# The mixer's memory, the order of the first weight loads, and the place of the expert scatter in a one-core decoder step

## The chip, the cores and the metric

The kernel runs on one core of a Trainium2 chip. The time is the device time of one launch in microseconds; lower is better. Engines are named by their usual names: TensorE (PE), VectorE (DVE), ScalarE (ACT), GpSimd (POOL) and SyncE (SP), whose queue issues nearly all DMAs.

## The reference

One layer of a decoder is computed in float32 for 256 prompt tokens and 8 sequences of 8 sample tokens, 320 tokens of width 1024. Two recurrent mixers share one input projection: a gated delta rule with 4 heads and a state of 128 x 128 each, and an mLSTM with 4 heads and a state of 64 x 128 each. The 8 sample sequences bring their states (`state_gdn`, `state_mlstm_c`, `state_mlstm_n`, `state_mlstm_m`) and all new states are outputs. Then comes a mixture of experts, which takes most of the time:

```python
logits = (xt @ router_w + router_b)
top_val, top_idx = lax.top_k(logits, TOP_K)          # 4 of 32
gates = jax.nn.softmax(top_val, axis=-1)
...
hgu = xb @ w_gu[e] + b_gu[e]                         # 1024 -> 2048
gate = jnp.minimum(hgu[:, :D_FF], SWIGLU_LIMIT)
up = jnp.clip(hgu[:, D_FF:], -SWIGLU_LIMIT, SWIGLU_LIMIT)
act = (up + 1.0) * gate * jax.nn.sigmoid(SWIGLU_ALPHA * gate)
return act @ w_down[e] + b_down[e]                   # 1024 -> 1024
```

The weights of one expert are 8 MiB (`w_gu`) and 4 MiB (`w_down`). A gated per-layer embedding and a last RMSNorm follow.

## The kernel before

Everything is written out by hand: one program per engine, ordered by semaphores. Tokens are held in three tiles of 128, 128 and 64 rows (`X[:, t, :]`, t = 0, 1, 2; tile 2 has the sample tokens).

**The ring.** `ring` has 12 slots of 2048 floats per partition (1 MiB each). In the expert phase slots 0 to 7 hold the eight chunks of an expert's `w_gu`, slots 8 to 11 the four chunks of its `w_down`. `load_pair` (L258 to L262) fills two slots with one DMA of 2 MiB and adds to `w_full{c}`; TensorE adds to `w_used` after each chunk. Before that phase the same memory serves the mixers: slots 0 to 5 hold the convolution's input `xcf` (whose place the `strips` take later), `qkv`, the prompt states `Sp`, `Cp` and most of the sample state `S` (8 sequences x 4 heads of 128 x 128), and slots 6 and 7 the rest of `S` and `Cs`. Slots 8 to 11 hold the parts of `w_in` and `w_out`. The buffers `szo`, `qm`, `kp`, `va` and `lvl` have memory of their own, and the per-layer product `pw` (ScalarE's `ple_out`, L1472) reuses `szo` and `va`.

**SyncE's queue** (L290 to L402) is one list of DMAs and waits. From L330 on: store the prompt's states, then slots 0 to 3 of expert 0 (L341, after `wqS_ps` 2), the eight small stores of `m_s`, the per-layer inputs, the `gdn_s` store of 2 MiB (L351), slots 8 to 11 (L355), slots 4 and 5 once `gdn_s` is stored, `bdr`, the stores of `c_s` and `n_s` (L362, L364), a wait for `C_stored`, slots 6 and 7, and then the pairs of expert 1 as block 0 uses its chunks. After the routing tables a loop follows (L378) with, per block, four pairs of `w_gu` of the next block and two of `w_down` of this one.

**The expert loop.** Each block takes up to 64 tokens of one expert. There are at least 32 blocks. On TensorE (`expert`, L1141) block b is: eight `up_chunk`s (L1105) into banks 0 and 1; between them three parts of `scatter(b - 2)` (L1087), one each after chunks 1, 2 and 4, all through banks 5 and 6, so that each part waits until VectorE's `add_y` (L2089) has added the part before to `X`; after chunk 5 `gather(b + 1)` (L1063), after chunk 7 `turn_rows(b + 1)` (L1072); then `turn_select(b - 1)` (L1079, bank 2), the four `down_chunk`s of block b - 1 (L1116, bank 4), and `turn_hidden(b)` (L1127, banks 2 and 3). The first block (age 0) has no down part, and the second (age 1) no scatter. ScalarE copies what TensorE leaves in the banks (`take_rows` L1485, `take_hidden` L1489, `take_select` L1494, `take_y` L1498). VectorE (`expert`, L2129) makes the selection matrices (L2072, L2085), works on the hidden values (`hidden`, L2102 to L2127), adds to `X`, and writes `xg` (L2078), the operand of the next block's `up_chunk`s. VectorE also computes the routing tables (L2155 to L2170) while TensorE works on block 0.

Of the kernel before, what the change touches and what calls it, by code (L numbers as in the profile page):

```python
# [12 lines left out]
P = 128  # L13
# [43 lines left out]
def build(nc, a, o):  # L57
    with ExitStack() as ctx:
# [14 lines left out]
        szo = sb("szo", [P, 8, NTOK])  # L73
        qm = sb("qm", [P, H, NTOK])
        kp = sb("kp", [P, 2, NTOK])
        va = sb("va", [P, 3, H, DK + 1])
# [16 lines left out]
        lvl = sb("lvl", [P, 7, P])  # L93
# [50 lines left out]

        xcf = take(NCH * XC)
        xc = xcf.rearrange("p (c t) -> p c t", c=NCH)
        qkv = take(NCH * NTOK).rearrange("p (c t) -> p c t", c=NCH)
        Sp = take(H * DK).rearrange("p (h v) -> p h v", h=H)
        Cp = take(2 * (DK + 1)).rearrange("p (q v) -> p q v", q=2)
        S = take(NSEQ * H * DK).rearrange("p (s h v) -> p s h v", s=NSEQ, h=H)  # L150
        assert at >= 6 * SLOTW
        Cs = take(NSEQ * 2 * (DK + 1)).rearrange("p (s q v) -> p s q v", s=NSEQ, q=2)
# [83 lines left out]
        szf = szo[:, :, :].rearrange("p c t -> p (c t)")  # L236
        pw = [szf[:, 0:D], szf[:, D:2 * D], va[:, :, :, :].rearrange("p t h v -> p (t h v)")[:, 0:D]]
# [44 lines left out]
        LAST_ORDER = (2, 0, 1)  # L282
        ROUTED = {"larg": 1, "member": 2, "gates": 3, "tables": 4}
# [7 lines left out]
        def _(sp):  # L291
# [38 lines left out]

            sp.wait_ge(sem("Sp_done"), 2)
# [7 lines left out]
            sp.wait_ge(sem("p_stored"), 48)  # L339
            sp.wait_ge(sem("wqS_ps"), 2)  # L340
            for c in range(0, 4, 2):  # L341
                load_pair(sp, 0, c)
            sp.wait_ge(sem("mnew"), 3)
            for s in range(NSEQ):
                sp.dma_start(o["m_s"][0, s:s + 1, :], ms[LS * s:LS * s + 1, 2, MNEW, :]).then_inc(sem("out"), 16)
            sp.wait_ge(sem("mix"), 6)
            for t in range(3):
# [4 lines left out]
                .then_inc(sem("S_stored"), 16)  # L352
            sp.wait_ge(sem("x1_ps"), 5)
            for c in range(NGU, NCK, 2):
                load_pair(sp, 0, c)  # L355
            sp.wait_ge(sem("S_stored"), 16)
            for c in range(4, 6, 2):
                load_pair(sp, 0, c)
            sp.wait_ge(sem("lg_part"), 2)
            sp.dma_start(bdr, a["expert_b_down"].rearrange("o e n -> (o e) n")).then_inc(sem("bdr_in"), 16)  # L360
            sp.wait_ge(sem("Cs_done"), 3)
# [5 lines left out]
            sp.wait_ge(sem("C_stored"), 16)  # L367
            for c in range(6, 8, 2):
                load_pair(sp, 0, c)
            for c in range(0, NGU, 2):  # L370
                sp.wait_ge(sem("w_used"), used(0, c + 1))
                load_pair(sp, 1, c)
# [26 lines left out]
            for m in range(2):  # L399
                sp.wait_ge(sem("y_ready"), 3 + m)  # L400
                sp.dma_start(y_out[0][P:2 * P, 512 * m:512 * m + 512], X[:, 1, 512 * m:512 * m + 512]).then_inc(sem("out"), 16)
            sp.wait_ge(sem("out"), 16 * (2 + NSEQ + 4))  # L402
# [3 lines left out]
        def _(pool):  # L406
# [22 lines left out]
            fill(va[:, :, :, DK:DK + 1], 1.0)  # L429
            fill(qm[:], 0.0)  # L430
# [50 lines left out]
            fill(lvl[:], 0.0)  # L481
# [41 lines left out]
        def _(pe):  # L523
# [365 lines left out]
            def m_num(t):  # L889

                R = ROWS[t]
                pe.wait_ge(sem("sT"), t + 1)
                pe.wait_ge(sem("mnew"), t + 1)
                for h in range(H):
                    last = mm(PB[4 + 3 * (h // 2)][0:R, 129 * (h % 2):129 * (h % 2) + 129], M_ST[0:R, h, 0:R], va[0:R, t, h, :],
                              start=True, stop=True)
                last.then_inc(sem("num_ps"), 1)
# [10 lines left out]
            def m_update(t):  # L908

                pe.wait_ge(sem("nums"), t + 1)  # L910
                for q in range(2):
                    for hh in range(2):
                        last = mm(PB[4][:, 129 * q:129 * q + 129], M_KW[:, 2 * q + hh, :], va[:, t, 2 * q + hh, :],
                                  start=(hh == 0), stop=(hh == 1))
                last.then_inc(sem("dC_ps"), 1)
# [147 lines left out]
            def gather(b):  # L1063

                pe.wait_ge(sem("sel"), b + 1)
                for t in range(3):
                    for h in range(2):
                        last = mm(PB[7][SL * h:SL * h + SL, :], SEL[:, t, :], XS[:, t, 512 * h:512 * h + 512],  # L1068
                                  start=(t == 0), stop=(t == 2), skip_group_check=True)
                last.then_inc(sem("xrow_ps"), 1)  # L1070
# [8 lines left out]
            def turn_select(b):  # L1079

                pe.wait_ge(sem("selg"), b + 1)
                pe.wait_ge(sem("up"), b + 1)
                for t in range(3):
                    last = turn(PB[2][:, P * t:P * t + P], SELG[:, t, :, :].rearrange("p h s -> p (h s)"), ident[:, :])
                last.then_inc(sem("selT_ps"), 1)

            def scatter(b, t):  # L1087

                if t == 0:
                    pe.wait_ge(sem("selT"), b + 1)  # L1090
                    pe.wait_ge(sem("yS"), b + 1)
                if t < 2:
                    pe.wait_ge(sem("x2"), 6 * b + 2 * t + 1)
                for d in range(2 if t == 2 else 1):
                    for h in range(2):
                        r = (h + d) % 2
                        if t < 2:
                            last = mm(PB[5 + h][:, :], SELT[SL * h:SL * h + SL, P * t:P * t + P], yS[SL * h:SL * h + SL, :],  # L1098
                                      start=True, stop=True)
                        else:  # L1100
                            last = mm(PB[5 + h][64 * r:64 * r + 64, 0:256], SELT[SL * h:SL * h + SL, 256:320],  # L1101
                                      yS[SL * h:SL * h + SL, 256 * r:256 * r + 256], start=True, stop=True, skip_group_check=True)
                last.then_inc(sem("x2_ps"), 1)
# [23 lines left out]
            def turn_hidden(b):  # L1127

                pe.wait_ge(sem("hS"), b + 1)
                if not (type(b) is int and b == 0):  # L1130
                    pe.wait_ge(sem("selT"), b)
                for m in range(KD):
                    last = turn(PB[2 + m // 4][:, P * (m % 4):P * (m % 4) + P], hS[:, spread(m, 4)], ident[:, :])  # L1133
                last.then_inc(sem("hT_ps"), 1)
# [6 lines left out]
            def expert(b, age):  # L1141
                pe.wait_ge(sem("xg"), b + 1)
                for c in range(NGU):
                    if age >= 2 and c == 4:
                        pe.wait_ge(sem("x2"), 6 * (b - 2) + 5)
                    up_chunk(b, c)
                    if age == 0 and c == 2:
                        for t in range(3):
                            last = turn(PB[2][0:NE, OFF[t]:OFF[t] + ROWS[t]], gateb[0:ROWS[t], t, 0:NE], ident[0:ROWS[t], 0:ROWS[t]])
                        last.then_inc(sem("turned"), 1)  # L1150
                    if age >= 2 and c in (1, 2, 4):
                        scatter(b - 2, c // 2 if c > 1 else 0)
                    if c == 5:
                        gather(b + 1)
                    if c == 7:
                        turn_rows(b + 1)
                if age >= 1:
                    turn_select(b - 1)
                    down(b - 1)
                turn_hidden(b)  # L1160
# [42 lines left out]
            turn_select(last_b)  # L1203
# [40 lines left out]
        def _(act):  # L1244
# [48 lines left out]
            def proj_out(j):  # L1293
# [14 lines left out]
                elif name == "vb":  # L1308
                    R = ROWS[c]
                    last = A(va[0:R, c, :, 0:DK], src[0:R, :].rearrange("p (h v) -> p h v", h=H), ACT.Copy)  # L1310
# [168 lines left out]

            ple_out(0)  # L1480
# [13 lines left out]
            def take_select(b):  # L1494
                act.wait_ge(sem("selT_ps"), b + 1)
                A(SELT, PB[2][:, 0:3 * P], ACT.Copy).then_inc(sem("selT"), 1)
# [9 lines left out]
            def expert(b, age):  # L1506
# [7 lines left out]
                if age >= 1:  # L1514
                    take_select(b - 1)
                    take_y(b - 1)

# [9 lines left out]
            take_select(last_b)  # L1527
# [27 lines left out]
        def _(dve):  # L1555
# [368 lines left out]
            def m_spread(q):  # L1924

                for hh in range(2):
                    ins = V.tensor_tensor(vexp_m[2 * q + hh][:, :, :], bc(va[0:64, 2, 2 * q + hh, 0:DK], 1, 4), bc(inds4[:, :], 2, DK), ALU.mult)
# [161 lines left out]
            def add_y(b, t):  # L2089
                R = ROWS[t]  # L2090
                dve.wait_ge(sem("x2_ps"), 3 * b + t + 1)
                for h in range(2):
                    if t < 2:
                        dst = X[0:R, t, 512 * h:512 * h + 512]
                        ins = V.tensor_tensor(dst, dst, PB[5 + h][0:R, :], ALU.add)  # L2095
                    else:
                        for r in range(2):
                            dst = X[0:64, 2, 512 * h + 256 * r:512 * h + 256 * r + 256]
                            ins = V.tensor_tensor(dst, dst, PB[5 + h][64 * r:64 * r + 64, 0:256], ALU.add)  # L2099
# [29 lines left out]
            def expert(b, age):  # L2129
# [4 lines left out]
                if age >= 2:  # L2134
                    for t in range(3):
                        add_y(b - 2, t)
# [122 lines left out]
```

## Time and profile before

| | us |
|---|---|
| median of 3 runs | 1330.31 |
| lowest and highest run | 1326.93, 1332.0 |
| span of the profiled execution | 1324.3 |

The page gives no time for the profiled execution other than its span, which runs from its first to its last instruction. The profile shows three stretches: the mixers until about 334 us, the 32 blocks of the expert phase until about 1257 us, and the end (last block, per-layer embedding, last norm) until 1324.3 us. In the rows, x is the number of instructions, "idle before" the time that the engine stood idle ahead of a piece and what ended it, and PEclk the granted TensorE clock as a share of 2.4 GHz.

### The profile page before, as it was taken

Reading aid. Unit: us, or ns where it says so; the run is one execution under the profiler, and the core shown is the slowest. Engines: PE = TensorE matmul, PEld = TensorE weight load, DVE = VectorE, ACT = ScalarE, POOL = GpSimd, SP = SyncE. Lnnn points to the kernel's source line nnn. Section 1 sums busy time; section 2 is a strip of 40 time slices with the busy share of each in tenths; the row PEclk is TensorE's granted clock in tenths of the full one; section 3 lists DMA queues with packets and bytes.
Section 4 is the critical chain, followed back from the end, with each engine's and each line's share of the span. In section 5 each row is a group of like instructions: output and inputs, shape, how many; then the busy total and the mean of one; then the engine's idle time right before and its main releaser. Section 6 shows DMA issues by size and latency. Waiting matters only on the chain.

```text
span 1324.3 us, 17044 instructions
## 1 busy us (share of the span) xinstructions
PE 1271.7 (96%) x6270; PEld 541.0 (41%) x6270; DVE 522.5 (39%) x1148; ACT 211.3 (16%) x421; POOL 46.3 (3%) x104
## 2 busy tenths in 40 slices
PE   6999898889899999999999999999999999999997
PEld 4764687644333333333333333333333333333333
DVE  2683444755723333433333343333334333333233
ACT  2451102142101101100110100011011000110112
POOL 5100001100000000000000000000000000000000
PEclk9999999999999999999999999999999999999999
DMA  8431110147699999999999999999999999999941
GB/s 247 122 111 64 64 65 10 67 170 283 260 430 428 429 428 429 428 429 429 430 428 429 429 428 428 429 428 430 428 429 429 428 429 429 428 430 429 428 168 40
DMA packets 56517, 438.30 MB, mean 331 GB/s; under 512 B 12586, under 2 KB 19895, under 8 KB 31882
## 3 DMA queue, kind: packets, MB, share of 16 engines
q1 hardware_dynamic: 56368, 437.89, 79.8%
q8 instruction: 18, 0.29, 0.1%
q14 instruction: 9, 0.07, 0.0%
q10 hardware_dynamic: 122, 0.04, 0.0%
HBM read 432.89 MB, written 5.02 MB: 331 GB/s over the span
## 4 chain that ended last, share of the span: by engine, by line
PE 64%; DMA 30%; DVE 3%; issue 2%; ACT 1%; POOL 0%; SPq 0%; DVEq 0%; POOLq 0%; ACTq 0%
DMA ring<-in_expert_w_gu 29%; PE bank L1112 22%; PE bank L1123 9%; PE bank L589 8%; PE bank L1098 4%; PE bank L1068 3%; PE bank L765 2%; PE bank L587 2%; PE bank L1133 1%; PE bank L1221 1%; PE bank L674 1%; PE bank L686 1%; PE bank L1076 1%; PE bank L684 1%; PE bank L1101 1%
## 5 line engine op out<-in xcount | busy, mean ns | idle before, releaser
L1112 PE MATMUL bank<-ring,SC 128*64 128x512 f32 x2048 | 477.2, 600 | 8.3 <-DMA ring<-in_expert_w_gu 3.8
L1112 PEld LDWEIGHTS bank<-ring,SC 128*64 128x64 f32 x2048 | 136.5, 137 | 297.6 <-issue 250.1
L1123 PE MATMUL bank<-ring,SC 128*64 128x512 f32 x1024 | 226.8, 595 | 0.0
L2108 DVE TENSOR_TENSOR SC<-bank,bgu 128x256 f32<-128x256 f32 x128 | 48.2, 418 | 225.2 <-PE bank L1133 225.2
L1123 PEld LDWEIGHTS bank<-ring,SC 128*64 128x64 f32 x1024 | 70.6, 137 | 133.3 <-issue 123.8
L589 PE MATMUL bank<-xT,ring 128*128 128x320 f32 x384 | 113.0, 442 | 6.6 <-ACTq L1319 5.6
L2078 DVE TENSOR_TENSOR SC<-bank,gmoe 128x512 f32<-128x512 f32 x33 | 22.8, 692 | 220.2 <-PE bank L1076 220.2
L2095 DVE TENSOR_TENSOR X<-X,bank 128x512 f32<-128x512 f32 x120 | 76.9, 683 | 50.9 <-PE bank L1098 50.9
L1487 ACT ACTIVATE SC<-bank 128x512 f32<-128x512 f32 x33 | 19.7, 597 | 460.8 <-PE bank L1068 460.8
L1068 PE MATMUL bank<-XS,SC 128*64 128x512 f32 x396 | 90.6, 592 | 0.7 <-DVE SC L2072 0.7
L2099 DVE TENSOR_TENSOR X<-X,bank 64x256 f32<-64x256 f32 x120 | 50.1, 418 | 94.6 <-PE bank L1101 92.8
L589 PEld LDWEIGHTS bank<-xT,ring 128*128 128x128 f32 x384 | 71.0, 192 | 36.1 <-ACTq L1319 7.5
L1098 PE MATMUL bank<-SC 64*128 64x512 f32 x240 | 67.7, 641 | 0.0
L1068 PEld LDWEIGHTS bank<-XS,SC 128*64 128x64 f32 x396 | 28.4, 137 | 57.5 <-issue 56.0
L1500 ACT ACTIVATE SC<-bank 128x512 f32<-128x512 f32 x31 | 18.5, 597 | 202.7 <-PE bank L1123 202.7
L1133 PEld LDWEIGHTS bank<-ident,SC 128*128 128x128 f32 x256 | 33.4, 210 | 25.9 <-issue 25.2
L445 POOL TENSOR_TENSOR nst<-nst,mhalf 128x1 f32<-128x1 f32 (+1 forms) x12 | 6.4, 541 | 1037.8 <-DVE nst L1581 1017.5
L1133 PE MATMUL bank<-ident,SC 128*128 128x128 f32 x256 | 39.4, 297 | 0.5 <-ACT SC L1492 0.5
L1098 PEld LDWEIGHTS bank<-SC 64*128 64x128 f32 x240 | 18.1, 184 | 48.7 <-issue 24.3
L1491 ACT ACTIVATE SC<-bank 128x512 f32<-128x512 f32 x32 | 19.1, 597 | 95.1 <-PE bank L1112 95.1
L765 PE MATMUL bank<-ring,xT 128*128 128x512 f32 x64 | 30.4, 605 | 1.2 <-DVE X L1596 0.8
L1504 ACT ACTIVATE SC<-SC 128x512 f32<-128x512 f32 x32 | 20.2, 630 | 60.5 <-DVE SC L2116 60.5
(480 smaller groups left out, 1014.5 us busy)
## 6 DMA issues: line engine op xcount, KB each, us to landing
ring<-in_expert_w_gu SPq DMA_DIRECT2D x128, 2048.0 KB, 23.5
ring<-in_expert_w_down SPq DMA_DIRECT2D x64, 2048.0 KB, 23.8
ring<-in_w_in SPq DMA_DIRECT2D x7, 2048.0 KB, 7.9
ring<-in_w_out SPq DMA_DIRECT2D x2, 2048.0 KB, 8.4
ring<-in_ple_gate_w SPq DMA_DIRECT2D x4, 1024.0 KB, 14.8
out_gdn_s<-ring SPq DMA_DIRECT2D x1, 2048.0 KB, 9.4
X<-in_x_prompt SPq DMA_DIRECT2D x2, 512.0 KB, 5.9
SC<-in_ple_w SPq DMA_DIRECT2D x1, 1024.0 KB, 5.4
```

The source lines that it names most:

```text
L587: ins = mm(out[0:ROWS[c], :], xT[:, k, OFF[c]:OFF[c] + ROWS[c]], w[:, k, :], start=(k == 0), stop=(k == KD - 1))
L589: ins = mm(out[:, 0:NTOK], w[:, k, c * P:c * P + P], xT[:, k, :], start=(k == 0), stop=(k == KD - 1))
L765: ins = mm(PB[0][:, :], xT[:, k, OFF[t]:OFF[t] + P], wo[:, k, 512 * n:512 * n + 512], start=(k == 0), stop=(k == KD - 1))
L1068: last = mm(PB[7][SL * h:SL * h + SL, :], SEL[:, t, :], XS[:, t, 512 * h:512 * h + 512], start=(t == 0), stop=(t == 2), skip_group_check=True)
L1098: last = mm(PB[5 + h][:, :], SELT[SL * h:SL * h + SL, P * t:P * t + P], yS[SL * h:SL * h + SL, :], start=True, stop=True)
L1112: last = mm(PB[j][SL * h:SL * h + SL, :], xg[:, c % 4, c // 4, :], w[:, FF * h + 512 * j:FF * h + 512 * j + 512], start=(c == 0), stop=(c ...
L1123: last = mm(PB[4][SL * h:SL * h + SL, :], act_t[:, 2 * (c - NGU) + kk, :], w[:, D * kk + 512 * h:D * kk + 512 * h + 512], start=(c == NGU ...
L1133: last = turn(PB[2 + m // 4][:, P * (m % 4):P * (m % 4) + P], hS[:, spread(m, 4)], ident[:, :])
L2078: tell(V.tensor_tensor(xg, PB[7][:, :].rearrange("p (j h s) -> p j h s", j=4, h=2), bc(gmoe[:, :, :].rearrange("p h j -> p j h"), 3, SL), ...
L2095: ins = V.tensor_tensor(dst, dst, PB[5 + h][0:R, :], ALU.add)
L2099: ins = V.tensor_tensor(dst, dst, PB[5 + h][64 * r:64 * r + 64, 0:256], ALU.add)
L2108: ins = V.tensor_tensor(out[:, 4 * i:4 * i + 4, :], PB[2 + i][:, :].rearrange("p (k h s) -> p k h s", k=4, h=2)[:, :, h, :], bgu[:, c0 + 4 ...
```

## The change

1. **Memory.** The sample states `S` (as `Sf`) and `Cs` get memory of their own. `szo`, `qm`, `kp`, `va` and `lvl` move into the ring. Slots 0 and 1 now hold `qkv`; slots 2 and 3 hold `qm`, `kp`, `Sp`, `Cp` and two tiles of `va`; slots 4 to 7 hold `xcf`, `szo`, `lvl` and the third tile of `va`. `pw` reuses `Sf`, so `ple_out` on ScalarE first waits for the store of `gdn_s`.
2. **SyncE's queue.** The pairs of expert 0 are issued one by one, each after the last use of what its slots held. The pairs of expert 1 follow, and only then the stores `m_s`, `c_s` and `n_s`. No load waits for `C_stored` or `S_stored` any more.
3. **The expert block.** `scatter(b - 2)` runs in one place, after chunk 3, through six banks (5, 6, 3, 4, 2, 7), in the order of tiles 0, 2, 1. `turn_rows(b + 1)` and `turn_select(b - 1)` (now in bank 5) move behind the down chunks and stand ahead of `turn_hidden(b)`. The gather waits for the adds of tiles 0 and 2, the down chunks for all of them.

```diff
-        szo = sb("szo", [P, 8, NTOK])
-        qm = sb("qm", [P, H, NTOK])
-        kp = sb("kp", [P, 2, NTOK])
-        va = sb("va", [P, 3, H, DK + 1])
+        Sf = sb("Sf", [P, NSEQ * H * DK])
+        S = Sf[:, :].rearrange("p (s h v) -> p s h v", s=NSEQ, h=H)
+        Cs = sb("Cs", [P, NSEQ, 2, DK + 1])
...
-        pw = [szf[:, 0:D], szf[:, D:2 * D], va[:, :, :, :].rearrange("p t h v -> p (t h v)")[:, 0:D]]
+        pw = [Sf[:, D * t:D * t + D] for t in range(3)]
...
+        Y_ORDER = (0, 2, 1)
+        Y_BANKS = [(5, 6), (3, 4), (2, 7)]
...
+            sp.wait_ge(sem("wqS_ps"), 1)
+            sp.wait_ge(sem("strips"), 2)
+            load_pair(sp, 0, 0)
             sp.wait_ge(sem("Sp_done"), 2)
...
             sp.wait_ge(sem("p_stored"), 48)
+            sp.wait_ge(sem("kb_ps"), 3)
+            load_pair(sp, 0, 2)
             sp.wait_ge(sem("wqS_ps"), 2)
-            for c in range(0, 4, 2):
-                load_pair(sp, 0, c)
-            sp.wait_ge(sem("mnew"), 3)
-            for s in range(NSEQ):
-                sp.dma_start(o["m_s"][0, s:s + 1, :], ...)
+            load_pair(sp, 0, 4)
             sp.wait_ge(sem("mix"), 6)
...
             sp.wait_ge(sem("Ss_done"), H)
             sp.dma_start(o["gdn_s"].rearrange("o s h k v -> k (o s h) v"), S.rearrange("p s h v -> p (s h) v"))\
                 .then_inc(sem("S_stored"), 16)
+            sp.wait_ge(sem("vx"), H + 2)
+            load_pair(sp, 0, 6)
             sp.wait_ge(sem("x1_ps"), 5)
             for c in range(NGU, NCK, 2):
                 load_pair(sp, 0, c)
-            sp.wait_ge(sem("S_stored"), 16)
-            for c in range(4, 6, 2):
-                load_pair(sp, 0, c)
             sp.wait_ge(sem("lg_part"), 2)
             sp.dma_start(bdr, a["expert_b_down"].rearrange("o e n -> (o e) n")).then_inc(sem("bdr_in"), 16)
+            for c in range(0, NGU, 2):
+                sp.wait_ge(sem("w_used"), used(0, c + 1))
+                load_pair(sp, 1, c)
+            sp.wait_ge(sem("mnew"), 3)
+            for s in range(NSEQ):
+                sp.dma_start(o["m_s"][0, s:s + 1, :], ...)
             sp.wait_ge(sem("Cs_done"), 3)
...
-            sp.wait_ge(sem("C_stored"), 16)
-            for c in range(6, 8, 2):
-                load_pair(sp, 0, c)
-            for c in range(0, NGU, 2):
-                sp.wait_ge(sem("w_used"), used(0, c + 1))
-                load_pair(sp, 1, c)
             sp.wait_ge(sem("routed"), ROUTED["tables"])
...
+            sp.wait_ge(sem("C_stored"), 16)
+            sp.wait_ge(sem("S_stored"), 16)
             sp.wait_ge(sem("out"), 16 * (2 + NSEQ + 4))
...
-            fill(va[:, :, :, DK:DK + 1], 1.0)
-            fill(qm[:], 0.0)
+            for t in range(3):
+                fill(va[t][:, :, DK:DK + 1], 1.0)
+            fill(qm, 0.0)
...
-            def gather(b):
+            def gather(b, age=0):
                 pe.wait_ge(sem("sel"), b + 1)
+                if age >= 2:
+                    pe.wait_ge(sem("x2"), 6 * (b - 3) + 5)
...
-            def scatter(b, t):
...
+            def scatter(b):
+                pe.wait_ge(sem("selT"), b + 1)
+                pe.wait_ge(sem("yS"), b + 1)
+                pe.wait_ge(sem("up"), b + 2)
+                pe.wait_ge(sem("x2"), 6 * b + 1)
+                for t in Y_ORDER:
+                    for d in range(2 if t == 2 else 1):
+                        for h in range(2):
+                            r = (h + d) % 2
+                            out = PB[Y_BANKS[t][h]]
...
                 for c in range(NGU):
-                    if age >= 2 and c == 4:
-                        pe.wait_ge(sem("x2"), 6 * (b - 2) + 5)
                     up_chunk(b, c)
...
-                    if age >= 2 and c in (1, 2, 4):
-                        scatter(b - 2, c // 2 if c > 1 else 0)
+                    if age >= 2 and c == 3:
+                        scatter(b - 2)
                     if c == 5:
-                        gather(b + 1)
-                    if c == 7:
-                        turn_rows(b + 1)
+                        gather(b + 1, age)
+                if age >= 2:
+                    pe.wait_ge(sem("x2"), 6 * (b - 2) + 7)
                 if age >= 1:
-                    turn_select(b - 1)
                     down(b - 1)
+                turn_rows(b + 1)
+                if age >= 1:
+                    turn_select(b - 1, 5)
                 turn_hidden(b)
...
+            act.wait_ge(sem("S_stored"), 16)
             ple_out(0)
...
                 take_hidden(b)
                 if age >= 1:
-                    take_select(b - 1)
                     take_y(b - 1)
+                    take_select(b - 1, 5)
...
                 if age >= 2:
-                    for t in range(3):
+                    for t in Y_ORDER:
                         add_y(b - 2, t)
```

## Rows read from the trace of the kernel before

**Rows 1.** The page, its first line.

```profile
span 1324.3 us, 17044 instructions
```

**Rows 2.** Busy time of each engine, clock, DMA share and GB/s, a late stretch of the loop.

```profile
core 0: us, PE busy (x) PEld busy (x) DVE busy (x) ACT busy (x) POOL busy (x), PEclk, DMA share, GB/s
...
797.00:1238.00 441.00, 436.84 (x2089) 149.94 (x2089) 149.10 (x345) 49.59 (x90) 0.00 (x0) 1.00 1.01 429
```

**Rows 3.** The chain that ended last: start us, us, what.

```profile
797.51 24.28 DMA ring<-in_expert_w_gu
...
826.88 24.28 DMA ring<-in_expert_w_gu
...
1237.92 1.94 PE bank L1112 x8
```

**Rows 4.** The page's DMA issues: count, KB each, median us from issue to landing.

```profile
ring<-in_expert_w_gu SPq DMA_DIRECT2D x128, 2048.0 KB, 23.5
ring<-in_expert_w_down SPq DMA_DIRECT2D x64, 2048.0 KB, 23.8
...
out_gdn_s<-ring SPq DMA_DIRECT2D x1, 2048.0 KB, 9.4
...
out_c_s<-ring SPq DMA_DIRECT2D x1, 1024.0 KB, 16.8
```

**Rows 5.** SyncE's queue in order of time: start us, us, what it issues.

```profile
270.54 2.36 SPq L345 DMA_DIRECT2D out_m_s<-ms  x8
...
304.66 0.40 SPq L351 DMA_DIRECT2D out_gdn_s<-ring  x1
...
326.04 0.39 SPq L362 DMA_DIRECT2D out_c_s<-ring  x1
326.48 4.97 SPq L364 DMA_DIRECT2D out_n_s<-nrow  x1
342.88 32.99 SPq L262 DMA_DIRECT2D ring<-in_expert_w_gu  x9
```

**Rows 6.** TensorE in order of time, blocks 0 and 1.

```profile
334.27 5.37 PE L1112 MATMUL bank<-ring,SC 128*64 128x512 f32 x24 [0.99 <-DVE SC L2078]
...
350.69 5.10 PE L1112 MATMUL bank<-ring,SC 128*64 128x512 f32 x16 [2.68 <-DMA ring<-in_expert_w_gu]
...
365.70 3.65 PE L1112 MATMUL bank<-ring,SC 128*64 128x512 f32 x16 [0.47 <-DMA ring<-in_expert_w_gu]
```

**Rows 7.** TensorE in order of time, block 2 and the start of block 3.

```profile
384.47 3.65 PE L1112 MATMUL bank<-ring,SC 128*64 128x512 f32 x16
388.06 1.13 PE L1098 MATMUL bank<-SC 64*128 64x512 f32 x4
...
395.63 0.66 PE L1101 MATMUL bank<-SC 64*64 64x256 f32 x8
...
404.10 0.74 PE L1076 MATMUL bank<-ident,SC 128*128 128x128 f32 x4
...
405.10 7.09 PE L1123 MATMUL bank<-ring,SC 128*64 128x512 f32 x32
412.12 1.23 PE L1133 MATMUL bank<-ident,SC 128*128 128x128 f32 x8
413.28 3.65 PE L1112 MATMUL bank<-ring,SC 128*64 128x512 f32 x16
```

**Rows 8.** Busy times as in rows 2, around the stores and the first waits.

```profile
328.00:334.00 6.00, 3.94 (x18) 1.33 (x16) 2.28 (x9) 1.67 (x3) 0.00 (x0) 1.00 0.81 199
334.00:343.00 9.00, 8.72 (x41) 3.22 (x43) 8.45 (x19) 0.43 (x1) 0.00 (x0) 1.00 0.11 5
...
350.00:355.00 5.00, 4.31 (x14) 1.42 (x16) 3.75 (x8) 0.00 (x0) 0.00 (x0) 0.66 1.00 429
```

**Rows 9.** VectorE and ScalarE in order of time, each at single places.

```profile
353.76 0.19 DVE L2170 CAST etab<-etabf 128x56 int32<-128x56 f32 x1
...
404.88 0.69 DVE L2078 TENSOR_TENSOR SC<-bank,gmoe 128x512 f32<-128x512 f32 x1 [6.79 <-PE bank L1076]
...
319.07 0.60 ACT L1478 ACTIVATE szo<-bank 128x512 f32<-128x512 f32 x1 [4.23 <-PE bank L1034]
```

## What was predicted, before the changed kernel was seen

> **What bounds the kernel now.** I read the span first [rows 1], then the stretches of the expert loop [rows 2], then the chain of waits through it [rows 3], and last the issues of SyncE's queue beside TensorE's instructions, where the loop starts [rows 5, 6]. From 797 to 1238 us the DMA engines are full (share 1.01, 429 GB/s) while TensorE is also nearly full (436.84 of 441 us) [rows 2]. Which of the two limits? The chain answers: once a block it runs through a DMA of `expert_w_gu`, and these pieces start 29.37 us apart (797.51, 826.88) [rows 3]. A block needs 6 pairs (a pair is one load of two ring slots), so a pair costs 29.37/6 = 4.895 us; 2 MiB in that time is 428 GB/s, the rate of rows 2. TensorE, where it isn't held up, takes 384.47 to 413.28 = 28.81 us a block [rows 7]. So the DMA stream is the limit by 0.56 us a block, and TensorE only looks like one.
>
> A check of that. 128 + 64 loads are 192 pairs, so 32 blocks [rows 4]. TensorE waits for slots 4/5 of expert 1 until 365.70 [rows 6]. From there the stream brings 4 more pairs up to the same slots of expert 2, then 29 blocks of six: 365.70 + 4 x 4.895 + 29 x 29.37 = 1237.0. The last piece of the chain after a DMA starts at 1237.92 [rows 3]. The stream has no hole in between, so the end is: when the stream starts, plus what it must still carry, plus the 86.4 us from 1237.92 to 1324.3. Only the first, the second, or what is put into the stream can move the time.
>
> The start itself: the `c_s` store, issued at 326.04, lands 16.8 us later [rows 4, 5]; SyncE waits for it because the states lie in slots 6/7, and only at 342.88 come slots 6/7 of expert 0, and behind them in the same queue the pairs of expert 1. TensorE, which began block 0 at 334.27, waits until 350.69 for them [rows 6]. The DMA engines are idle in between (share 0.11 from 334 to 343) [rows 8].
>
> **The change, part by part.**
>
> *Early pairs.* All twelve slots of expert 0 can be full before 334: slots 0 to 5 are issued from the mixers on, slots 6/7 right behind the `gdn_s` store. So the one pair that stood at the head of the stream, 4.9 us, is gone. And expert 1's first pair no longer stands behind it: TensorE has used chunks 0 and 1 at 334.27 + 3.6 = 337.9, SyncE issues at about 338.1, and a lone pair lands 7.8 us after its issue (342.88 to 350.69) [rows 5, 6]: 345.9. TensorE frees a pair in 3.6 us, the DMA fills one in 4.9, so the four land up to 345.9 + 3 x 4.9 = 360.6. Before, slots 6/7 of expert 1 came at 365.70 + 4.9 = 370.6. That is 10.0 us gained at this point.
>
> *Stores in the stream.* `m_s`, `c_s` and `n_s` now stand behind expert 1's first four pairs, ahead of expert 2's. On SyncE they are 2.36 + 0.39 + 4.97 = 7.7 us of issuing [rows 5]: from 351.8 (block 0's last chunk used) to 359.6, so expert 2's first pair is issued at 360.0 and lands at 367.8 at the earliest. On the DMA engines they take S. Low end: 1 MiB at 429 GB/s, 2.4 us. From 328 to 334 the share is 0.81 of 6 us, mostly these two [rows 8]: 4.9, less 0.3 for the tail of `bdr`. High end: all of it until `c_s` landed, 328.2 to 342.8 = 14.6. I take 4.6, because from 334 to 343 the share is only 0.11 [rows 8]: the long landing is a few late packets, and the engines as a whole were free. The pair then lands at 360.6 + 4.6 + 4.9 = 370.1, against 370.6 + 4.9 = 375.5 before. **Gain 5.4 us**; with S low 375.5 - 367.9 = 7.6; with S high a loss of 4.6.
>
> "DMA: Bandwidth & Descriptors" of the Trainium skill (Anatomy of one DMA) says that a DMA's fixed time is mostly the receipt of its last write, which can be surprisingly long where the target is HBM. By that the 16.8 us are latency and not occupation; the same page (Queues, rings and completion order) has a later semaphore wait for every earlier write of its engine, which would delay expert 2's landing but not the data behind it. The trace's 0.11 agrees with the first; nothing here shows the second. By the first the sum stands; by the second too, as block 2 begins only about 381.
>
> *TensorE in the loop.* The 32 `down` matmuls and their change of kind take 7.02 us, 16 `up` matmuls 3.59 [rows 7]: 0.214 each and 0.16 for a change. The three scatters are 1.06 + 1.06 + 0.59 us; in one place they save two changes and some of their filling, 0.45. Transposes now 1.0 and 1.16 us; side by side they save one change and one filling, 0.3. The block goes from 28.81 to about 28.05. The stream hides all of it: **nothing**, with a cover of 29.37 - 28.05 = 1.3 us a block; beyond it 0.1 us a block would cost 3 us. New waits: the gather wants two of three adds done; it comes 3.4 us behind the scatters, and the adds before it are 1.3 + 1.7 us, overlapping them. Rows are turned last but two: VectorE starts 0.78 us after that turn starts and takes 0.69 [rows 7, 9], so `xg` is ready at about 1.6, the next block begins at 2.05 us. Both fit.
>
> *Block 1.* It may start once the tables are written (353.95) and `xg` taken, 0.69 us [rows 9]: about 354.9, before 358.14 (block 0's turns stood behind the DMA). Not on the path, but TensorE has more lead, about 13 us over expert 2's first pair.
>
> *Tail.* In the last blocks the wait shifts from slots 4/5 to slots 10/11, as the scatter and turns no longer lie ahead of the `down` chunks. The turns of rows and selection, 1.0 us less 0.16, now come after it: **+0.8 us**.
>
> *The rest.* ScalarE waits for the `gdn_s` store before `ple_out`: issued at 304.66, landing 9.4 us later, 314.1, against a start at 319.07 [rows 4, 5, 9]; cost nothing. Two more small memsets on GpSimd lie in the wait for the inputs. The mixer buffers in the ring keep their instructions. SyncE's earlier waits are for work that its next store needs anyway or that is done by then. I price these at zero, 1 us either way.
>
> **Sum.** -5.4 + 0.8 = -4.6 us on the span: 1319.7. The page gives no other time of the profiled execution; the median of the runs is 6.0 us above its span, and I carry that over: **1325.7 us**. By the bounds of S: 1330.3 - 7.6 + 0.8 = 1323.5, and 1330.3 + 4.6 + 0.8 = 1335.7.
>
> **The rivals.**
> - *The stores hold the stream (slower).* If a DMA engine that carries the late packets of `c_s` and `n_s` does nothing else until they are done, every later pair is late by it, for good: 1335.7. The gain is 10.0 - S - 0.8, so it decides from S = 9.2 on. For: 16.8 us to landing, an idle-looking stretch that is not quite idle. Against: a share of 0.11. Chance 0.15.
> - *Nothing reaches the end.* Something ahead of 334 is later (early pairs against a store or `wo`), or the stream is refilled as late as before: 1329 to 1332. For: two of the three edits are off the path. Against: 9 us of empty DMA engines. Chance 0.12.
> - *TensorE's clock falls after the joined turns (slower).* It was at 0.66 from 350 to 355, after 2.68 us of idling, and 16 matmuls took 5.10 instead of 3.65 us [rows 6, 8]. If 2.05 us of turns did the same in each block, at 1.2 GHz they would take twice as long and the next matmuls 1.45 more: 28.05 + 3.5 = 31.55, 2.2 over the stream, 30 times: 1390. Against: the turns of rows 7 are followed by full speed. "TensorE: Matmul & The Clock Gate" (Part 4) says that transposes don't count as busy for the clock; the trace shows no such fall after 1.16 us of them. Chance 0.03.
> - *More than counted.* S hidden in a pause, and TensorE's 0.75 us in the last blocks kept: 1321. Chance 0.10.
>
> **How the numbers follow.** The forecast has 0.60, with its own range of 1323 to 1328. About 0.5% is what a measurement can tell from no change: under 1323.7 or over 1337.0. The runs lie 5 us apart, so a fifth or more of the forecast's chance falls under 1323.7: with the last rival that makes 0.28 faster. Slower by more needs the clock, or the stores with a high run: 0.08. The rest is 0.64. The range takes in both ends of S and 2 us of repeat: 1320.5 to 1336.
>
> **What would show it.** In the profile after: no wait of TensorE in block 0 or for slots 6/7; expert 1's first issue at 338; DMA share of 1.0 from 340 on but for the stores; expert 2's first pair landed near 370; blocks of 28.05, then from about the twelfth on 29.37; the last DMA wait near 1247, at slots 10/11. Wrong: a period that isn't 29.37, a block 1 that starts later than 356, or a second dip of the DMA rate after 360.

## The result, and the profile after

The changed kernel takes **1334.03 us** (median of 20 runs, 1329.14 to 1340.69) against 1329.49 us before (20 runs, 1325.2 to 1333.0). The ratio is 1.0044, with a 95% interval of 1.003 to 1.0058: slower, by less than 1%. I had forecast 1325.7 us and faster. The time lies in the stated range, but on the wrong side of no change, at the rival "the stores hold the stream" (1335.7, chance 0.15).

The page of the changed kernel, its first line and its line of bytes per second in 40 slices:

```profile
span 1328.3 us, 17017 instructions
...
GB/s 245 126 107 64 64 64 22 118 169 257 285 337 428 428 429 427 429 428 429 428 429 428 428 429 428 429 428 429 428 429 428 429 429 428 428 428 430 428 160 40
```

The span is 4.0 us longer than before [rows 1]. The twelfth slice (365 to 398 us) is at 337 GB/s, where the stream should have been full since 340. SyncE's queue in order of time (start us, us, what it issues) shows what was put in:

```profile
303.95 0.40 SPq L358 DMA_DIRECT2D out_gdn_s<-Sf  x1
305.15 4.63 SPq L266 DMA_DIRECT2D ring<-in_expert_w_gu  x1
309.82 1.88 SPq L266 DMA_DIRECT2D ring<-in_expert_w_down  x2
...
337.23 13.85 SPq L266 DMA_DIRECT2D ring<-in_expert_w_gu  x4
351.12 2.35 SPq L372 DMA_DIRECT2D out_m_s<-ms  x8
353.51 0.40 SPq L374 DMA_DIRECT2D out_c_s<-Cs  x1
353.97 7.09 SPq L376 DMA_DIRECT2D out_n_s<-nrow  x1
363.45 1.69 SPq L266 DMA_DIRECT2D ring<-in_expert_w_gu  x3
```

The early pairs do what was forecast: expert 1's first pair is issued at 337.2 instead of behind 342.9 [rows 5]. Expert 2's first pair is issued at 363.45. The busy times of five stretches of the changed kernel (columns as in rows 2):

```profile
328.00:336.00 8.00, 5.99 (x28) 2.42 (x30) 4.16 (x16) 1.67 (x3) 0.00 (x0) 1.00 0.01 3
336.00:358.00 22.00, 20.61 (x101) 7.74 (x99) 20.95 (x36) 4.02 (x6) 0.00 (x0) 1.00 0.90 356
358.00:363.00 5.00, 5.00 (x26) 1.64 (x24) 1.20 (x4) 0.00 (x0) 0.00 (x0) 1.00 1.06 322
363.00:372.50 9.50, 9.50 (x46) 3.16 (x44) 0.00 (x0) 1.68 (x3) 0.00 (x0) 1.00 0.78 48
...
400.00:1240.00 840.00, 817.63 (x3977) 287.82 (x3975) 284.00 (x659) 98.02 (x173) 0.00 (x0) 1.00 1.01 429
```

From 363 to 372.5 us the DMA share is 0.78 and 48 GB/s are moved; I call this stretch the hole. In the kernel before the share was 0.11 with 5 GB/s after the stores [rows 8]: now there are loads behind the stores, issued from 363.45 on, and they hardly move. The share is no measure of work here, for it goes over 1 while little is moved:

```profile
364.00:366.00 2.00, 2.00 (x12) 0.65 (x10) 0.00 (x0) 0.00 (x0) 0.00 (x0) 1.00 0.38 0
366.00:368.00 2.00, 2.00 (x12) 0.72 (x10) 0.00 (x0) 0.60 (x1) 0.00 (x0) 1.00 1.62 115
```

TensorE in order of time, blocks 0 to 2:

```profile
333.54 5.37 PE L1123 MATMUL bank<-ring,SC 128*64 128x512 f32 x24 [0.99 <-DVE SC L2090]
...
354.00 10.52 PE L1123 MATMUL bank<-ring,SC 128*64 128x512 f32 x48 [0.88 <-DVE SC L2090]
...
379.78 3.65 PE L1123 MATMUL bank<-ring,SC 128*64 128x512 f32 x16 [0.41 <-DMA ring<-in_expert_w_gu]
384.66 3.65 PE L1123 MATMUL bank<-ring,SC 128*64 128x512 f32 x16 [1.23 <-DMA ring<-in_expert_w_gu]
```

Block 0 runs through, block 1 starts at 354.0 instead of 358.1, and block 2 waits for expert 2's first pair until 379.8; that pair I had put at 370.1. All lead is gone at once, and the chain of waits runs through the DMA from here to the end, 29.35 us a block:

```profile
408.08 25.48 DMA ring<-in_expert_w_down
433.60 3.68 PE bank L1134 x16
437.43 25.49 DMA ring<-in_expert_w_down
...
1230.27 25.49 DMA ring<-in_expert_w_down
1255.80 3.65 PE bank L1134 x16
```

**A measure for the experiments.** The runs of every kernel here spread over 8 us or more, and the traces show why: in some of them TensorE's granted clock falls in the mixers, with and without the change. The windows from 310 to 330 us of the changed kernel, and then of experiment 2, there with two earlier ones:

```profile
310.00:320.00 10.00, 10.00 (x74) 4.96 (x71) 4.20 (x12) 4.59 (x6) 1.09 (x2) 1.00 1.01 381
320.00:330.00 10.00, 9.36 (x43) 4.52 (x43) 6.78 (x31) 1.96 (x4) 0.00 (x0) 1.00 0.78 326
```

```profile
220.00:230.00 10.00, 7.52 (x26) 5.07 (x25) 2.33 (x10) 2.52 (x4) 2.14 (x2) 0.83 0.00 0
260.00:270.00 10.00, 7.78 (x147) 5.61 (x150) 2.74 (x10) 0.52 (x2) 0.00 (x0) 0.84 0.08 15
...
310.00:320.00 10.00, 10.00 (x64) 4.95 (x62) 4.04 (x9) 3.99 (x5) 1.09 (x2) 0.83 1.04 335
320.00:330.00 10.00, 10.00 (x40) 4.37 (x37) 1.92 (x7) 1.19 (x2) 0.00 (x0) 0.66 0.98 419
```

From 317 to 326 us of experiment 2 the granted clock stands at 0.50, which is 1.2 GHz; the values between are means over a fall. Block 0 then starts at 342.4, 8 us later than in the kernel before, by all its falls together. So beside each median stands the **rest**: the span less the start of block 0 (the first `up` matmuls), which takes this out. Before: 1324.3 - 334.3 = 990.0. Changed: 1328.3 - 333.5 = 994.8.

The rest comes from one execution of each kernel. A second measure is the mean span of those runs in which the mean granted clock of the whole run was highest (0.997 for the kernel before and experiment 6, 0.998 or 0.999 for the others); it is the last column of the table. The differences from the kernel before agree within 1.8 us between the two measures, so smaller ones are not shown by either.

### The profile page after: what moved, and what is told of

It reads as the page before. It is cut to its first block, busy times and chain, and to the rows that moved or that the text cites. A ratio compares the mean times of both kernels' runs of the same rounds, so it can differ in the third digit from the quotient of the medians.

```text
span 1328.3 us, 17017 instructions
## 1 busy us (share of the span) xinstructions
PE 1258.0 (95%) x6270; PEld 542.4 (41%) x6270; DVE 522.2 (39%) x1148; ACT 214.4 (16%) x421; POOL 46.6 (4%) x106
## 4 chain that ended last, share of the span: by engine, by line
DMA 58%; PE 33%; DVE 5%; issue 2%; ACT 1%; POOL 0%; SPq 0%; DVEq 0%; POOLq 0%; ACTq 0%
DMA ring<-in_expert_w_down 58%; PE bank L1134 9%; PE bank L598 8%; PE bank L774 2%; PE bank L596 2%; PE bank L1123 1%; PE bank L1232 1%; PE bank L683 1%; PE bank L695 1%; PE bank L693 1%; DMA X<-in_x_sample 1%; PE bank L1244 1%; PE bank L1024 1%; DVE SC L2178 0%; PE bank L1199 0%
## 5 line engine op out<-in xcount | busy, mean ns | idle before, releaser
L1123 PEld LDWEIGHTS bank<-ring,SC 128*64 128x64 f32 x2048 | 139.1, 137 | 312.7 <-issue 261.7
L1134 PEld LDWEIGHTS bank<-ring,SC 128*64 128x64 f32 x1024 | 70.8, 137 | 160.7 <-issue 128.7
L1144 PE MATMUL bank<-ident,SC 128*128 128x128 f32 x256 | 36.1, 284 | 0.5 <-ACT SC L1504 0.5
```

Source lines behind the costliest of these rows:

```text
L1123: last = mm(PB[j][SL * h:SL * h + SL, :], xg[:, c % 4, c // 4, :], w[:, FF * h + 512 * j:FF * h + 512 * j + 512], start=(c == 0), stop=(c ...
L1134: last = mm(PB[4][SL * h:SL * h + SL, :], act_t[:, 2 * (c - NGU) + kk, :], w[:, D * kk + 512 * h:D * kk + 512 * h + 512], start=(c == NGU ...
```

## The experiments

| run | median us, ratio to before | span | block 0 | rest | span at the highest clock (runs) |
|---|---|---|---|---|---|
| before | 1329.49 | 1324.3 | 334.3 | 990.0 | 1324.5 (9) |
| changed | 1334.03, 1.0044 (1.003 to 1.0058) | 1328.3 | 333.5 | 994.8 | 1328.4 (8) |
| 1: n_s at the end | 1326.45, 0.9977 (0.996 to 0.9994) | 1319.6 | 334.1 | 985.5 | 1319.6 (3) |
| 2: c_s at the end | 1331.46, 1.0017 (0.9998 to 1.0035) | 1334.1 | 342.4 | 991.7 | 1326.8 (5) |
| 3: before, n_s at the end | 1323.91, 0.9955 (0.9938 to 0.9971) | 1323.5 | 342.2 | 981.3 | 1316.7 (2) |
| 4: all three at the end | 1320.31, 0.9931 (0.9907 to 0.9955) | 1316.4 | 334.2 | 982.2 | 1315.6 (2) |
| 5: memory and queue only | 1335.32, 1.0025 (1.0008 to 1.0043) | 1336.7 | 342.8 | 993.9 | 1327.9 (4) |
| 6: expert block only | 1330.81, 0.9999 (0.9983 to 1.0014) | 1329.9 | 340.8 | 989.1 | 1325.4 (4) |
| 7: n_s as 128 x 64 bytes | 1329.62, 0.9988 (0.9973 to 1.0003) | 1326.2 | 338.9 | 987.3 | 1322.0 (2) |
| 8: half of n_s in place | 1339.36, one run | 1337.5 | 342.5 | 995.0 | |
| 9: 5 and 4 together | 1318.66, 0.9929 (0.9903 to 0.9955) | 1314.5 | 332.8 | 981.7 | 1316.3 (6) |
| 10: 256 elements in place | 1334.95, one run | 1333.2 | 339.9 | 993.3 | |
| 11: 1024, own 64 bytes | 1336.87, one run | 1335.0 | 341.1 | 993.9 | |
| 12: 256 x 16 bytes | 1330.13, one run | 1328.3 | 339.8 | 988.5 | |

The runs of before beside the experiments with an interval had medians of 1329.8 to 1330.2; each ratio is to the runs beside it.

**Theories.** A: the 4-byte writes of `n_s` block the way of the loads behind them. B: the `c_s` store does. C: it is SyncE's time to issue `n_s`.

**Experiment 1: n_s at the end of the changed kernel.**

```diff
-            sp.dma_start(o["n_s"]..., nrow...)          # ahead of expert 2's first pair
...
             sp.dma_start(fgain, ...)
+            sp.dma_start(o["n_s"]..., nrow...)
```

> The changed kernel with one DMA moved: the n_s store (2048 elements of 4 bytes) is issued at the end, behind the loads of the last weights and of the final gain; c_s and m_s stay where they are, ahead of expert 2's first pair. Theory A (the 4-byte writes of n_s fill the path to HBM, and loads behind them stand still until they are done, 363 to 372.5 us in the changed kernel's trace): the hole goes, expert 2's first pair lands about 10 us earlier (near 369 instead of 379.4), the span falls from 1328.3 to about 1318, and the time to 0.995 of the kernel before (about 1323.5). Theory B (the c_s store is what stops the stream; n_s is only behind it): the hole stays, time within 1 us of the changed kernel (1333). Theory C (it is SyncE's issue time of n_s, 7 us, that delays the next pairs; the data path is free): the pairs are issued at about 358.5 instead of 363.5, about 5 us are gained.

Rest 985.5, 9.3 us less than the changed kernel (8.8 by the spans at the highest clock). The ratio of 0.9977 is above the 0.995 that A gave, and the median is 7.6 us below the changed kernel's; how many runs have falls of the clock goes into each median (3 of these 12 were at its highest, 8 of the changed kernel's 20). In the window of the hole the engines are now full:

```profile
363.00:372.50 9.50, 9.50 (x46) 3.16 (x44) 0.00 (x0) 1.68 (x3) 0.00 (x0) 1.00 1.01 401
```

One 8 KB store cost the change its gain and as much again. B is out. A holds against C: the next pair is issued 5 us sooner here, at 358.4, so C alone would have given about 5.

**Experiment 2: c_s at the end instead.**

> The changed kernel with the c_s store (1 MiB) moved to the end, behind the final gain's load; n_s stays ahead of expert 2's first pair. Theory A: the hole behind n_s stays and only the 3.3 us in which c_s moved are gained: about 1330, span about 1325. Theory B: the hole goes, 12 us gained, about 1321. Theory C: about 3 us gained, as by A.

Rest 991.7: 3.1 us gained (1.6 by the spans at the highest clock), about the bytes of `c_s` and no more. The hole is still there, now from 368 to 378:

```profile
368.00:378.00 10.00, 10.00 (x50) 3.40 (x48) 0.03 (x1) 0.60 (x1) 0.00 (x0) 1.00 0.80 50
```

SyncE's queue shows that late issuing is not what makes it:

```profile
362.39 0.40 SPq L374 DMA_DIRECT2D out_n_s<-nrow  x1
366.69 13.18 SPq L266 DMA_DIRECT2D ring<-in_expert_w_gu  x4
```

Without `c_s` ahead of it the same `n_s` store is issued in 0.40 us instead of 7.09, and the next pair comes 24.3 us after block 0's start, as in experiment 1 (358.4 - 334.1), instead of 29.9. The hole stays even so.

**Experiment 3: the kernel before, with only n_s moved to its end.**

> The kernel before with the n_s store alone moved to the end, behind the final gain's load. Theory A: the landing of c_s at 342.8 was late because of n_s; now it lands at about 333, slots 6/7 of expert 0 are issued there instead of at 342.9, TensorE does not wait in block 0, expert 1's slots 4/5 land at about 355.5 instead of 365.7, and the whole stream is 9 to 10 us earlier: 0.9925 of the kernel before, about 1320, without any of the change. Theory B: c_s lands as late as before, no difference. Theory C: no difference beyond 1 us, since SyncE waits for C_stored anyway.

Rest 981.3 against 990.0: 8.7 us gained by moving one line, without the change (7.8 by the spans at the highest clock). The median fell by 6.3 us, to 0.9955 of the kernel before, less than the 0.9925 expected and less than the other two measures say; why stays open. SyncE's queue shows the way:

```profile
333.92 0.39 SPq L362 DMA_DIRECT2D out_c_s<-ring  x1
339.01 40.65 SPq L262 DMA_DIRECT2D ring<-in_expert_w_gu  x9
```

`c_s` is stored within 5.1 us of its issue instead of 16.8 [rows 4], and slots 6/7 are asked for 3 us before block 0 starts, not 8.6 us after [rows 5, 6]. So 11.7 of the 16.8 us of the wait that the change set out to remove were themselves the work of `n_s`.

**Experiment 4: m_s, c_s and n_s all at the end of the changed kernel.**

> The changed kernel with m_s, c_s and n_s all moved to the end, behind the final gain's load, so that nothing stands in the stream of expert weights. Compared from the start of block 0 to the end of the span (before 990.0, changed kernel 994.8, n_s moved 985.5, c_s moved 991.7 us). Theory A (4-byte writes of n_s hold the stream for 9 to 10 us, c_s only takes the 3.3 us of its bytes): the two gains add, 985.5 - 3.2 = 982.3, or 1318 us for the run. Rival (the stores were partly hidden in a pause of the stream, so that with n_s gone c_s costs nothing): 985 again. If stores at the end are not free there, it comes out slower than 985.5.

Rest 982.2, and 1320.31 us. The two gains add. At the end the stores are issued from 1250.7 on, while the last loads still run, but no load stands behind them, and the first output store is issued only at 1289.5. No kernel with `n_s` stored twice in a row was timed, so whether a second such store adds a second hole is not shown.

**Experiments 5 and 6: the two halves of the change alone.** 5 has the memory and SyncE's queue of the change with the old expert block, 6 the new expert block in the kernel before.

> Only the first half of the change: memory of the sample states, mixer buffers in the ring, pairs issued one by one, stores behind expert 1's pairs; the expert block is that of the kernel before. Theory A: all of the loss is here, 994.8 less the 0.8 us of the tail = 994.0 from block 0's start, 1333 for the run. Rival (the new expert block has a cost of its own through its waits): nearer to 990.

> Only the second half: scatter in one place through six banks, turns side by side behind the down chunks; memory and queue as before. The stream of loads is as before, so the only effect is the tail, +0.8 us: 990.8 from block 0's start, 1331 for the run, not to be told from no change. Blocks early in the loop 28.15 us instead of 28.81, later 29.37 in both. Rival (the new order slows or fastens the end by more): 988 or 993.

Rests 993.9 and 989.1. The loss is in the memory and queue half, as far as can be told. The new expert block is within 1 us of nothing (ratio 0.9999; rest 0.9 lower, span at the highest clock 0.9 higher). In its trace slots 6/7 came 1.4 us sooner after block 0's start than before (355.83 - 340.84 = 15.0 against 16.4 [rows 6]); less that, it costs 0.5, which is less than the rest can tell:

```profile
340.84 5.37 PE L1116 MATMUL bank<-ring,SC 128*64 128x512 f32 x24 [0.99 <-DVE SC L2082]
...
355.83 3.65 PE L1116 MATMUL bank<-ring,SC 128*64 128x512 f32 x16 [1.26 <-DMA ring<-in_expert_w_gu]
```

**Experiment 7: n_s in its place, in rows of 64 bytes.** The values land in another order in `n_s`.

```diff
-            sp.dma_start(o["n_s"].rearrange("o s (q h) (k u) -> (h k) (o s q) u", h=2, u=1),
-                         nrow[:, :, :].rearrange("p s (q u) -> p (s q) u", u=1), ...)
+            sp.dma_start(o["n_s"].rearrange("o s h k -> (o s h k)").rearrange("(p u) -> p u", u=2 * NSEQ),
+                         nrow[:, :, :].rearrange("p s q -> p (s q)"))
```

> The changed kernel with the n_s store in its place, of the same 8 KB, but written as 128 rows of 64 bytes instead of 2048 elements of 4 bytes (the values land in another order in n_s, so that output is a permutation). Theory A, in the form that it is the number of tiny writes that blocks the path: the hole goes, as with n_s at the end, 985.5 from block 0's start, 1324 for the run. Rival (any write to HBM whose receipt is outstanding holds back the reads behind it): the hole stays, 994.8.

Rest 987.3. The same bytes at the same place no longer block, so it is not the receipt of any write to HBM. For the 1.8 us above experiment 1 (2.4 by the spans) the queue shows a likely origin:

```profile
359.30 6.69 SPq L376 DMA_DIRECT2D out_n_s<-nrow  x1
368.51 7.82 SPq L266 DMA_DIRECT2D ring<-in_expert_w_gu  x4
```

```profile
368.00:371.00 3.00, 3.00 (x18) 1.00 (x16) 0.00 (x0) 0.00 (x0) 0.00 (x0) 1.00 0.64 140
371.00:380.00 9.00, 9.00 (x46) 3.01 (x44) 0.00 (x0) 1.68 (x3) 0.00 (x0) 1.00 1.00 426
```

SyncE is held 6.7 us at this store though it has only 128 rows, the next pair is issued late, and the engines run partly dry for 3 us. That is theory C, worth about 2 us, beside A. It takes `c_s` right ahead of `n_s`: without it (experiment 2) SyncE was held 0.40 us.

**Experiments 8, 10, 11 and 12: how many, how large, and where.** All keep a part of `n_s` in the old place and store the rest at the end: 1024 elements of 4 bytes (8), 256 of them (10), 1024 of them so that each partition writes into 64 bytes of its own (11), and 256 rows of 16 bytes (12). In 11 and 12 the values land in another order. SyncE is held 7.1 to 7.8 us at this store in all four, and the next pair comes 29.9 to 30.8 us after block 0's start (29.9 in the changed kernel), so they differ in what is written and hardly in when the next pair is issued.

> The changed kernel with n_s stored in two halves: 1024 elements of 4 bytes (sequences 0 to 3) in the old place, the other 1024 at the end. If the hole in the stream grows with the number of 4-byte writes (Theory A), half of the 9.3 us is left: about 990 from block 0's start, between 985.5 (none) and 994.8 (all). If it is a fixed cost of a store with such elements, it stays near 994; if it only starts beyond some backlog, it is near 986.

> The changed kernel with only 256 elements of n_s (4 bytes each, one sequence) stored in the old place and the other 1792 at the end. Half of the elements left the hole as it was (995.0 from block 0's start against 994.8 for all). If any 4-byte write costs the stream its 9 us, this is near 994 again; if the blocking begins between 256 and 1024 elements, or grows with the count up to there, it lies lower, down to 987.3 (the run with 64-byte rows: issue time only).

> The changed kernel with 1024 elements of n_s of 4 bytes in the old place, as in the run with one half, but each partition now writes into 64 bytes of its own in HBM (every second element of them), where before 16 partitions, fed by different DMA engines, wrote into the same 64 bytes; the other 1024 at the end. The values land in another order. If the blocking comes from several engines that write parts of the same 64 bytes, the hole goes: 987 from block 0's start. If it comes from 4-byte writes as such, it stays at 995.

> The changed kernel with half of n_s in the old place, as 256 rows of 16 bytes, and the other half, of the same form, at the end. 256 elements of 4 bytes left the span at 993.3 from block 0's start, 128 rows of 64 bytes at 987.3. If it is the 4-byte size that counts, this is near 987.5; if it is the number of small writes (256 is enough, 128 is not), or any size under 64 bytes, it is near 993. The values land in another order.

The windows of the hole in 8, in 10 and in 11:

```profile
372.00:381.00 9.00, 9.00 (x44) 3.02 (x42) 0.00 (x0) 1.68 (x3) 0.00 (x0) 1.00 1.01 42
```

```profile
370.00:378.00 8.00, 8.00 (x40) 2.62 (x38) 0.00 (x0) 1.68 (x3) 0.00 (x0) 1.00 0.93 68
```

```profile
370.00:378.00 8.00, 8.00 (x40) 2.69 (x38) 0.00 (x0) 0.60 (x1) 0.00 (x0) 1.00 0.77 76
```

Rests 995.0, 993.3, 993.9 and, with 16 bytes, 988.5. Against the 987.3 of experiment 7, where only the issue costs, that is 7.5 us for 2048 elements (the changed kernel), 7.7 for 1024 and 6.0 for 256: the hole hardly grows with the count. It is not that several partitions write into the same 64 bytes. It is there with 4 bytes and gone with 16. In experiment 12's window the engines are idle for want of issued loads for 2 us, as in experiment 7, and then run. Each of these four is one run, but the rests differ by 5 us, three times what the rest can tell, and the hole stands in the windows. A rival is left: in 8, 10 and 11 eight or more writes go into each 64 bytes of HBM, in 12 two and in 7 one. No run writes 4-byte elements 64 bytes apart, so size and crowding are not told apart; nor is the reading of 4-byte elements from SBUF told from the writing.

**Experiment 9: memory and queue of the change, old expert block, stores at the end.**

> The first half of the change alone (memory and queue, old expert block) with m_s, c_s and n_s behind the final gain's load. With the stream free of stores it starts as early as in the run with the whole change (982.2 from block 0's start). If the new expert block costs the tail 0.8 us and gives nothing back, this is 981.4; if shorter blocks of TensorE are worth something once the stream is early, it is above 982.2, and if TensorE is then the limit anywhere, by several us.

Rest 981.7, 0.5 below experiment 4 (the spans at the highest clock say 0.7 above): the new expert block gives nothing back that can be measured. At 1318.66 us this and experiment 4 can't be told apart by their intervals; both beat the kernel before and the changed one.

## Why the prediction was wrong

**The step that failed** is the price S of the stores in the stream. I took 4.6 us because from 334 to 343 the DMA engines had a share of 0.11, and read that as free engines. By the measured issue and my rates the four pairs are there by 337.2 + 7.8 + 3 x 4.9 = 359.7; expert 2's first pair was there at 379.8, so S = 379.8 - 359.7 - 4.9 = **15.2 us**, just above my upper end of 14.6. The parts, from the rests: 3.1 to 3.3 for `c_s` (experiments 2 and 4), 9.3 for `n_s` (experiment 1), of it 1.8 for the issue (7); the sum of 12.5 is what moving all three gave back (994.8 - 982.2 = 12.6). Of the other 2.7 us, 1.6 would pass without any store: TensorE frees the place late, and the pair lands at 366.2 (below) instead of 359.7 + 4.9 = 364.6. I had taken the long landing of `c_s` for a few late packets that leave the engines free; it was the sign of the small store behind it, and that one cost 9.3 us. The share of 0.11 was right, but nothing was queued then: a window without load can't tell a free path from a blocked one. The row that did tell was the 16.8 us of `c_s` beside 9.4 us for a store of twice the size [rows 4].

"DMA: Bandwidth & Descriptors" of the Trainium skill (Anatomy of one DMA, which is written for DMAs that GpSimd issues; these are SyncE's) led me to take the landing as latency of the receipt from HBM. The runs decide against that here: with `n_s` moved the same `c_s` store landed in 5.1 us (experiment 3), and the loads behind `n_s` stood still. The Specifications of that page of the Trainium skill say that transfers below 512 bytes are done as read-modify-write. If that alone were the cause, 16 and 64 bytes would block as well; they didn't (988.5, 987.3), so the rule alone does not give the limit either.

**What held.** *Limit:* 29.35 us a block in the chain, TensorE hidden behind it. *Early pairs:* issued 337.2 (forecast 338.1, with block 0 starting 0.7 sooner), block 1 at 354.0 (354.9). With no stores in the stream the gain is 990.0 - 982.2 = 7.8 us. By my terms expert 2's first pair, issued at 358.4 once block 1 has used its place (experiment 1), lands at 366.2, and 375.5 - 366.2 - 0.8 = 8.5. *Sum:* with S = 15.2 my terms give a loss of 15.2 - 10.0 + 0.8 = 6.0 us; the rest grew by 4.8, so the other terms were about 1 us off, as near as the rest can tell. *Median over span:* 6.0 carried over, 5.7 measured, by luck: an execution takes only 1.8 us more than its span (1330.08 and 1328.3), and both profiled ones were among those without a fall of the clock in the mixers. *Tail:* the last wait is at slots 10/11, as forecast; the +0.8 us are neither shown nor refuted (0.5 by the rests of experiments 6 and 9, 0.9 and -0.7 by the spans). The sign of being wrong that I had named, a second dip of the DMA rate after 360, is there.

**What was off at no price.** TensorE's free block is 28.16 us, forecast 28.05; experiment 1 shows it:

```profile
379.84 7.09 PE L1123 MATMUL bank<-ring,SC 128*64 128x512 f32 x32
386.86 1.13 PE L1109 MATMUL bank<-SC 64*128 64x512 f32 x4
387.91 0.66 PE L1112 MATMUL bank<-SC 64*64 64x256 f32 x8
388.51 1.13 PE L1109 MATMUL bank<-SC 64*128 64x512 f32 x4
...
408.00 7.09 PE L1123 MATMUL bank<-ring,SC 128*64 128x512 f32 x32
```

The scatters take 1.05 + 0.60 + 1.06 us, as when they stood apart; only the changes of kind between them and the `up` chunks are saved. The rival of the clock did not come: 1.00 from 400 to 1240, with the turns joined.

**The chances.** The rival that won had 0.15. The upper end of the range, 1336, is also too low by its own words: S high gave 1335.7, and 2 us of repeat were to come on top. Two rows spoke for it and one against; with a cost whose ends lie 12 us apart, on a path with no cover, its chance should have been near a half.

## What to carry to other kernels

When stores are moved into a full stream of loads, price them by what stands still behind them, and look for a store whose landing is long for its size: its neighbour may be the one that blocks. Keep stores of single 4-byte elements away from loads that are waited for; rows of 64 bytes did not block here, nor did rows of 16 bytes in the one run that had them. A shorter program on an engine behind a full DMA stream bought nothing; moving one line of the kernel before gained 6.3 us at the median, where the whole change lost 4.5.

## What the runs showed that I had not expected

A store to HBM in single 4-byte elements holds up the loads queued behind it and costs 6 to 8 us (42 to 76 GB/s instead of 429), nearly as much for 256 elements as for 2048; why, and how few are enough, stays open, as does whether 8 bytes do the same.

Both kernels have a second such store that the account above leaves out: `n_p`, 256 elements. SyncE's queue in the changed kernel, and what SyncE waited for:

```profile
257.97 0.47 SPq L344 DMA_DIRECT2D out_n_p<-ring  x1
266.06 3.19 SPq L266 DMA_DIRECT2D ring<-in_expert_w_gu  x2
```

```profile
SPq L266 <- DMA out_n_p<-ring: 7.2, 1, 7.2
```

It lands about 8 us after its issue, longer than the 5.1 us of the 1 MiB of `c_s` in experiment 3. So this store took 8 us even with no load behind it, and the load that waits for it was held that long; here that load had time.

In some runs of kernels with either expert block TensorE's granted clock falls to 1.2 GHz in up to four places between 220 and 330 us (means of 0.62 to 0.87 in the 10 us windows from 310 to 330). Together they move the start of block 0 by 5 to 9 us and go with most of the spread: the spans of the changed kernel are 1327 to 1330 where the run's mean clock is 0.998 or more, and 1337 to 1339 where it is 0.992 or less. What sets the falls off was not tried.
